# Spreading the last eight-block projections over more attention heads, and gating z in place

## The chip, the cores and the metric

One core of a Trainium2 chip. The metric is device time in microseconds (us). The kernel before takes 593.59 us, the median of three runs (592.86 to 594.03).

## What is computed

One layer of a hybrid block on x (1024 rows of 1024), all in float32: a normalised projection, a gated group A, a sparse-attention group B with eight heads, and an output projection added to x.

```python
h = rmsnorm(x, norm_gain); proj = h @ w_in
a_u, a_v, a_z, b_q, b_k, b_v, b_z, i_q, i_k, i_w = split_cols(proj, IN_SIZES)
ya = spatial_gating(a_u, a_v, ...)                      # group A
yb = sparse_attention(q, k, b_v, qi, ki, wi)            # top-256 keys per row, 8 heads of 64
oa = rmsnorm(ya per group);  ob = rmsnorm(yb per head)
mixed = concat[oa * silu(a_z), ob * silu(b_z)]
x = x + mixed @ w_out
```

## The kernel before

Float32 products are made from three matmuls of rounded parts (high by high, low by high, high by low). For each operand ScalarE (ACT) writes the high part and VectorE (DVE) the low part, the exact value less the high part. So one "block" of a projection, 128 rows of the contraction by 512 columns, is three matmuls on TensorE (PE).

Rows are worked in eight tiles t of 128. First come the projections chunk by chunk (`project`), the index scores and the threshold search. The chunk BZ (b_z) has eight units, one for each tile, of eight blocks each. Units 0 to 3 are made in the stage before the attention. Units 4 to 7, 32 blocks, are made inside it, as filling between the attention's dependent steps (`last_projections`).

The attention runs over 64 heads m = 8t + h. Each engine has its own program with one iteration for each head, and runs it strictly in order; semaphores tie them together. In iteration m:

- PE: in head h = 2 the transposes of the next tile's q; then the filling blocks of this head; `turn_y` in heads 1 and 5; in head 6 the two transposes `mT` of the finished tile; `pv` of the last pair of heads when m is even; `pT(m)`, the transposes of the probabilities; and `scores(m+2)`.
- ACT: `hi_mix` in head 6, `hi_q` in head 2, `copy_yT` in heads 0 and 4, then `hi_pT(m)`, `exps(m+1)`, and a weight block `hi_w` where one is due; in head 2 `y_square`.
- DVE: `y_rows`, `add_res`, `lo_mix`, `lo_q` in their heads; `bias_max(m+2)` and `lo_pT(m)`; `y_sums` in head 2, `mix_b` in head 4; a weight block `lo_w` where one is due; and one step of the late selection (`late`) in some heads.

How many filling blocks a head of PE gets is written out by hand: `STEPS_BZ` for the first heads, three in each of heads 0 to 9 and two in head 10. Heads 11 to 14 get none. From head 15 on the filling is the output projection of the tile before (`out_steps`), by `STEPS`: for tile 0 three blocks each in heads 15 and 16, two each in heads 17 to 20, one each in heads 21 and 22. The first eight blocks use the weight half O1, the last eight the half O2, and for tile 0 each waits for its own weight block (L1208).

When a BZ unit is complete (`last_units`: heads 2, 5, 7 and 10), ACT and DVE, at the start of their iteration, do `tanh_z` (ACT), `w_and`, that is one O1 weight block's high part (ACT), `twice_silu` (DVE) and `lo_w` (DVE, the low part). The rows then go to DRAM by `store_z` and come back by `load_z` when their tile is finished. The eight O2 weight blocks are made one in each head from `W_FROM`, which is the length of `STEPS_BZ`, 11: heads 11 to 18, at the end of ACT's iteration (L981) and of DVE's (L1753, after `mix_b` in head 4).

When a tile's rows yb are finished, POOL multiplies them by z into a separate tile `yz` (`finish_b`); DVE multiplies by the reciprocal norm (`mix_b`). `ysq` (the squares) and `yz` lie on the two buffers of `nat`, through which the BZ rows pass, so for tile 0 both wait until all z is stored. The SP queue loads z of tile t+1 after a wait, ahead of storing and reloading output tiles.

Lines used: PE blocks L1029 (projection) and L1195 (output), `scores` L1056 and L1057, `pv` L1165, `pT` L1150, `mT` L1188; ACT `tanh_z` L814, `hi_w` L727, `hi_q` L885, `hi_pT` L931, `exps` L915, `hi_mix` L958; DVE `twice_silu` L1631, `lo_w` L1335, `lo_q` L1638, `bias_max` L1657, `lo_pT` L1667, `y_rows` L1684, `lo_mix` L1705.

Of the kernel before, what the change touches and what calls it, by code (L numbers as in the profile page):

```python
# [34 lines left out]
F32 = mybir.dt.float32  # L35
# [5 lines left out]
ALU = mybir.AluOpType  # L41
# [3 lines left out]
P = 128  # L45
HALF = 64
BANK = 512
# [6 lines left out]
def hybrid_block(nc, x, norm_gain, w_in, sgu_norm_gain, sgu_w, sgu_b, q_norm_gain, k_norm_gain,  # L54
                 idx_k_norm_gain, branch_norm_gain, w_out, out):
    _, S, D = x.shape
    T = S // P
    KB = D // P
    G = sgu_w.shape[1]
    H = 8  # L60
    DH = q_norm_gain.shape[1]
    A_W = G * P
    B_W = H * DH
# [14 lines left out]
    KVI, IQ, BQ, AV, AU, AZ, BZ, O1, O2 = range(9)  # L78
# [18 lines left out]
    with ctx:  # L97
# [9 lines left out]
        top = [base]  # L107

        def place(name, shape, dt, at=None):
            n = size_of[dt]  # L110
            for s in shape[1:]:
                n *= s
            where = top[0] if at is None else at
            if at is None:
                top[0] = where + (n + 31) // 32 * 32
                assert top[0] <= nc.sbuf_usable_end, (name, top[0] - nc.sbuf_usable_end)
            return nc.alloc_sbuf_tensor_at(name, shape, dt, offset=where)
# [5 lines left out]
        stage = place("stage", [P, NSTAGE, BANK], F32)  # L123

        mixT_hi = place("mixT_hi", [P, KB, P], F32R, at=top[0] - 4 * NSTAGE * BANK)

# [25 lines left out]
        yb = [hi_f32[:, 4 * i:4 * i + 4, P * 4:P * 5] for i in range(2)]  # L154
# [29 lines left out]
        ident = place("ident", [P, P], F32)  # L184
        fold = place("fold", [P, DH], F32)
        nat = place("nat", [P, 2, BANK], F32)
        ysq = place("ysq", [P, B_W], F32, at=top[0] - 8 * BANK)
        yz = place("yz", [P, B_W], F32, at=top[0] - 4 * BANK)
        zone_k = top[0]
        kvi = place("kvi", [P, 2, N0], F32)  # L190
        khat = place("khat", [P, 2, 2, DH], F32)
# [181 lines left out]
        tp_slot = {key: n % 2 for n, key in enumerate(tp_plan)}  # L373


        STEPS_BZ = [3] * 10 + [2]
        assert sum(STEPS_BZ) == KB * (T - FREE)
        last_units = {}
        for m in range(len(STEPS_BZ)):
# [56 lines left out]
        def _(sp):  # L436
# [83 lines left out]
                        load_q(t)  # L520
            def load_z(t):
                if t >= 2:
                    sp.wait_ge(y_gated, t - 1)
                sp.dma_start(z_in[t % 2], z_dram[rows(t), :].rearrange("p (k c) -> p k c", c=P)
                             ).then_inc(z_loaded[t % 2], 16)

# [56 lines left out]
        def _(pool):  # L583
# [96 lines left out]
            def finish_b(t):  # L680

                pool.wait_ge(y_half, 2 * (t + 1))
                pool.wait_ge(z_loaded[t % 2], 16 * (t // 2 + 1))
                if t >= 1:
                    pool.wait_ge(mixB_done, t)
                else:
                    pool.wait_ge(z_stored[1], 16 * T // 2)
                pool.tensor_tensor(yz[:, :].rearrange("p (k c) -> p k c", c=P), yb[t % 2], z_in[t % 2],  # L688
                                   ALU.mult).then_inc(y_gated, 1)
                pool.wait_ge(y_ss, t + 1)  # L690
                pool.tensor_scalar(yr[:, :], yss[:, :], 1.0 / DH, EPS, ALU.mult, ALU.add).then_inc(y_step, 1)
                pool.wait_ge(y_step, 3 * t + 1)
                pool.tensor_tensor(yr[:, :], yr[:, :], nhalf[:, :], ALU.pow).then_inc(y_step, 1)
                pool.wait_ge(y_step, 3 * t + 2)

                factor = half_rstd[:, t:t + 1] if t >= FREE else 1.0
                pool.tensor_scalar(yr[:, :], yr[:, :], factor, 1.0, ALU.mult, ALU.mult).then_inc(y_step, 1)
# [6 lines left out]
        def _(act):  # L704
# [103 lines left out]
            def tanh_z(t):  # L808

                u = unit(BZ, t)  # L810
                act.wait_ge(proj_done, u + 1)
                act.wait_ge(half_rstd_ready, 1)
                act.wait_ge(z_stored[t % 2], 16 * (t // 2))
                act.activation(nat[:, u % 2, :], ps_proj[u % 2][:, :], ACT.Tanh,  # L814
                               scale=half_rstd[:, t:t + 1]).then_inc(z_tanh, 1)
# [39 lines left out]
            def w_and(c, t):  # L855
                hi_w(KB * (c + 1) + t)
# [52 lines left out]
            def exps(t, h):  # L909
                m = head_no(t, h)  # L910
                act.wait_ge(max_done, m + 1)
                if m >= 2 * H and h == 0:
                    act.wait_ge(rden_done, 2 * (t - 1))
                rows = probs[m % 2][:, 0:t + 1, :]
                act.activation(rows, rows, ACT.Exp,  # L915
                               bias=negmax[:, t % 2, h:h + 1], scale=-1.0,
                               accum_out=den[:, t % 2, h:h + 1]).then_inc(exp_done, 1)
# [25 lines left out]
            def y_square(t):  # L943
                act.wait_ge(y_half, 2 * (t + 1))
                if t > 0:
                    act.wait_ge(y_ss, t)
                else:
                    act.wait_ge(z_stored[0], 16 * T // 2)
                act.activation(ysq[:, :].rearrange("p (k c) -> p k c", c=P), yb[t % 2], ACT.Square).then_inc(y_sq, 1)

            def hi_mix(t):
# [11 lines left out]
            for t in range(T):  # L963
                for h in range(H):
                    m = head_no(t, h)
                    if m in last_units:
                        tanh_z(last_units[m])
                        w_and(BZ, last_units[m])
                    if h == MIX_AT and t > 0:
                        hi_mix(t - 1)  # L970
                    if h == Q_AT and t + 1 < T:
                        hi_q(t + 1)
                    if h == 0 and t > 0:
                        copy_yT(t - 1, 1)
                    if h == 4:
                        copy_yT(t, 0)
                    hi_pT(t, h)
                    if m + 1 < T * H:
                        exps(*divmod(m + 1, H))
                    if W_FROM <= m < W_FROM + KB:  # L980
                        hi_w(KB * O2 + m - W_FROM)  # L981
                    if h == 2 and t > 0:
                        y_square(t - 1)
# [294 lines left out]
        def _(dve):  # L1278
# [52 lines left out]
            def lo_w(n):  # L1331

                raw, gain, hi, lo = w_block(n)
                dve.wait_ge(w_hi_done, n + 1)
                dve.scalar_tensor_tensor(out=lo, in0=raw, scalar=gain, in1=hi.bitcast(F32), op0=ALU.mult,  # L1335
                                         op1=ALU.subtract).then_inc(w_lo_done, 1)
# [288 lines left out]
            def twice_silu(t):  # L1625


                u = unit(BZ, t)
                rows = nat[:, u % 2, :]
                dve.wait_ge(z_tanh, t - FREE + 1)  # L1630
                dve.scalar_tensor_tensor(out=rows, in0=rows, scalar=1.0, in1=ps_proj[u % 2][:, :],  # L1631
                                         op0=ALU.add, op1=ALU.mult).then_inc(proj_evac, 1)
# [56 lines left out]
            def mix_b(t):  # L1689
                dve.wait_ge(y_gated, t + 1)  # L1690
                dve.wait_ge(y_step, 3 * (t + 1))
                dve.tensor_tensor(yb[t % 2].rearrange("p k (a d) -> p k a d", d=DH),
                                  yz[:, :].rearrange("p (k a d) -> p k a d", a=2, d=DH),
                                  yr[:, :].rearrange("p (k a) -> p k a", a=2).unsqueeze(3).broadcast_to(
                                      [P, 4, 2, DH]), ALU.mult).then_inc(mixB_done, 1)

# [26 lines left out]
            for t in range(T):  # L1723
                for h in range(H):
                    m = head_no(t, h)
                    if m in last_units:
                        twice_silu(last_units[m])
                        lo_w(KB * O1 + last_units[m])
                    if h == YT_AT[0]:
                        y_rows(t, 0)  # L1730
                    if h == YT_AT[1] and t > 0:
                        y_rows(t - 1, 1)
                    if h == 1 and t > 1:
                        add_res(t - 2, 0)
                    if h == 6 and t > 1:
                        add_res(t - 2, 1)
                    if h == MIX_AT and t > 0:
                        lo_mix(t - 1, 0)
                        lo_mix(t - 1, 1)
                    if h == Q_AT and t + 1 < T:  # L1740
                        lo_q(t + 1)
                    if m + 2 < T * H:
                        if t < 4:
                            bias_max(*divmod(m + 2, H))
                    lo_pT(t, h)
                    if t >= 4 and m + 2 < T * H:
                        bias_max(*divmod(m + 2, H))
                    if h == 2 and t > 0:
                        y_sums(t - 1)
                    if h == 4 and t > 0:  # L1750
                        mix_b(t - 1)
                    if W_FROM <= m < W_FROM + KB:
                        lo_w(KB * O2 + m - W_FROM)  # L1753
                    if h in (1, 3, 7) or t >= 1 and h in (0, 6):
                        next(late, None)
# [36 lines left out]
```

## Time and profile before

| | |
|---|---|
| median of three runs | 593.59 us |
| the profiled execution, its time | 593.43 us |
| its span in the profile | 591.5 us |
| PE busy | 560.3 us (95% of the span) |
| DVE busy | 453.3 us (77%) |
| ACT busy | 382.7 us (65%) |
| POOL busy | 100.2 us (17%) |
| attention heads begin on PE | 320.7 us after the span's start |

The rows of a timeline give the start in us from the span's start, the duration, the engine, the line of the kernel, the operation, and the operands out<-in; in square brackets the engine's idle time before it and who released it. The program's names of tiles that share memory can be another tile's: `hi_f` and `lo_f` are the places of the high and low parts of x.

### The profile page before, as it was taken

The numbers are of one execution on the slowest core, as the hardware profiler recorded it, in microseconds if no ns is written. First come the engines' busy times: TensorE is split into PE (matmuls) and PEld (weight loads), VectorE is DVE, ScalarE is ACT, GpSimd is POOL, SyncE is SP. The second block draws the span as 40 slices with busy tenths as digits, with TensorE's granted clock in tenths as the row PEclk, the third lists the DMA queues.
The fourth block names the chain that finished last, engine by engine and source line by source line (L and its number), as shares of the span: only waits on it lengthen the run. The fifth ranks groups of instructions, "written<-read, shape, count | busy, mean of one in ns | idle before, by whom it ended". The sixth has DMA issues, their size and how long they took to land.

```text
span 591.5 us, 9077 instructions
## 1 busy us (share of the span) xinstructions
PE 560.3 (95%) x3038; PEld 476.9 (81%) x3038; DVE 453.3 (77%) x1198; ACT 382.7 (65%) x743; POOL 100.2 (17%) x172
## 2 busy tenths in 40 slices
PE   8999999999999999999997997999989899999987
PEld 7997888788788888888886876778878788888876
DVE  4885878998799999998893558878787878657631
ACT  5866677669998878897774546646545555555510
POOL 2750000124221134420000002012020010102020
PEclk9999999999999999999998996999989999999999
DMA  8723100112311112311112253020202011020122
GB/s 233 250 73 90 37 18 19 37 56 88 107 36 53 38 36 55 90 40 50 54 72 90 92 187 95 19 89 20 90 19 86 22 31 48 13 72 1 41 67 71
DMA packets 39981, 39.68 MB, mean 67 GB/s; under 512 B 6144, under 2 KB 28160, under 8 KB 39936
## 3 DMA queue, kind: packets, MB, share of 16 engines
q1 hardware_dynamic: 38896, 39.11, 22.0%
q8 instruction: 24, 0.39, 0.3%
q14 instruction: 21, 0.17, 0.1%
q10 hardware_dynamic: 1040, 0.00, 0.1%
HBM read 30.72 MB, written 8.39 MB: 66 GB/s over the span
## 4 chain that ended last, share of the span: by engine, by line
PE 82%; DVE 10%; ACT 4%; issue 3%; POOL 0%; DVEq 0%; POOLq 0%; ACTq 0%
PE ps_proj L1029 42%; PE ps_proj L1195 11%; PE ps_proj L1165 5%; PE ps_lg L1057 5%; PE ps_lg L1056 5%; PE ps_tp L1150 4%; PE ps_lg L1195 2%; DVE lo_f L1657 1%; PE ps_tp L1114 1%; DVE xT_lo L1667 1%; PE ps_lg L1006 1%; PE ps_tp L1188 1%; PE ps_tp L1046 1%; PE ps_tp L1178 1%; DVE xT_hi L1638 1%
## 5 line engine op out<-in xcount | busy, mean ns | idle before, releaser
L1029 PE MATMUL ps_proj<-w_hi,xT_hi 128*128 128x512 f32 (+1 forms) x432 | 165.0, 382 | 2.0 <-DVE w_lo L1335 2.0
L1029 PE MATMUL ps_proj<-w_lo,xT_hi 128*128 128x512 f32 (+1 forms) x432 | 161.6, 374 | 0.0
L1029 PE MATMUL ps_proj<-w_hi,xT_lo 128*128 128x512 f32 (+1 forms) x432 | 161.4, 374 | 0.0
L866 ACT ACTIVATE ps_lg<-score,cand 128x768 f32<-128x768 f32 (+2 forms) x96 | 96.1, 1001 | 11.1 <-DVE cand L1427 11.0
L1029 PEld LDWEIGHTS ps_proj<-w_hi,xT_hi 128*128 128x128 f32 x432 | 81.8, 189 | 15.0 <-DVE w_lo L1335 2.6
L1029 PEld LDWEIGHTS ps_proj<-w_lo,xT_hi 128*128 128x128 f32 x432 | 81.6, 189 | 15.0
L1029 PEld LDWEIGHTS ps_proj<-w_hi,xT_lo 128*128 128x128 f32 x432 | 81.9, 190 | 12.5
L931 ACT CAST xT_hi<-ps_tp 128x512 fp32r<-128x512 f32 (+3 forms) x96 | 43.8, 483 | 68.8 <-PE ps_tp L1150 68.6
L1667 DVE TENSOR_TENSOR xT_lo<-ps_tp,xT_hi 128x512 fp32r<-128x512 f32 (+3 forms) x96 | 50.8, 552 | 35.0 <-ACT xT_hi L931 34.7
L1150 PE MATMUL ps_tp<-ident,lo_f 128*128 128x128 f32 x288 | 44.9, 278 | 10.9 <-DVE hi_f L1684 5.8
L915 ACT ACTIVATE lo_f<-lo_f,negmax 128x128 f32<-128x128 f32 (+7 forms) x64 | 50.3, 785 | 1.6 <-DVE negmax L1657 1.4
L837 ACT ACTIVATE relu_sb<-ps_lg 128x384 f32<-128x384 f32 (+5 forms) x48 | 36.2, 759 | 18.5 <-PE ps_lg L1057 11.0
L1657 DVE CUSTOM_DVE_ANT_0 lo_f<-ps_lg,score 128x384 f32<-128x384 f32 (+5 forms) x48 | 42.4, 883 | 7.3 <-PE ps_lg L1057 7.0
L1150 PEld LDWEIGHTS ps_tp<-ident,lo_f 128*128 128x128 f32 x288 | 33.9, 145 | 16.0 <-DVE hi_f L1684 7.9
L1195 PE MATMUL ps_proj<-w_hi,mixT_hi 128*128 128x512 f32 x112 | 45.8, 409 | 0.9 <-DVE lo_f L1717 0.9
L1380 DVE SCALAR_TENSOR_TENSOR score<-relu_sb,idx_w,score 128x384 f32<-128x384 f32 (+5 forms) x42 | 39.9, 950 | 7.3 <-ACT relu_sb L837 4.9
L805 ACT ACTIVATE nat<-ps_proj,rstd_x 128x512 f32<-128x512 f32 x42 | 28.9, 688 | 25.2 <-PE ps_proj L1029 23.8
L1195 PE MATMUL ps_proj<-w_hi,xT_hi 128*128 128x512 f32 x112 | 44.4, 396 | 0.0
L1195 PE MATMUL ps_proj<-w_lo,mixT_hi 128*128 128x512 f32 x112 | 44.2, 395 | 0.0
L688 POOL TENSOR_TENSOR yz<-hi_f,lo_f 128x512 f32<-128x512 f32 x8 | 10.3, 1289 | 189.1 <-DVE hi_f L1684 143.3
L1056 PE MATMUL ps_lg<-k_hh,xT_hi 128*128 128x512 f32 (+3 forms) x96 | 38.4, 400 | 3.3 <-DVE xT_hi L1638 3.3
L1335 DVE SCALAR_TENSOR_TENSOR w_lo<-stage,g_in,w_hi 128x512 fp32r<-128x512 f32 x48 | 35.7, 748 | 5.5 <-ACT w_hi L727 5.2
(172 smaller groups left out, 1089.7 us busy)
## 6 DMA issues: line engine op xcount, KB each, us to landing
stage<-in_w_in_dram SPq DMA_DIRECT2D x48, 256.0 KB, 2.6
x_in<-in_x_dram SPq DMA_DIRECT2D x8, 512.0 KB, 5.7
lo_f<-in_x_dram SPq DMA_DIRECT2D x7, 512.0 KB, 4.0
out_dram<-lo_f SPq DMA_DIRECT2D x7, 512.0 KB, 3.5
q_scratch<-nat SPq DMA_DIRECT2D x8, 256.0 KB, 2.1
q_in<-q_scratch SPq DMA_DIRECT2D x8, 256.0 KB, 3.6
stage<-in_w_out_dram SPq DMA_DIRECT2D x8, 256.0 KB, 2.6
z_scratch<-nat SPq DMA_DIRECT2D x8, 256.0 KB, 2.0
```

The costliest lines, as they stand in the source:

```text
L837: act.activation(relu_sb[:, m % 2, 0:keys(t)], ps_lg[m % 2][:, 0:keys(t)], ACT.Relu).then_inc(relu_done, 1)
L866: act.activation(ps_lg[i % 2][:, 0:keys(t)], score[:, sc_off[t]:sc_off[t] + keys(t)], ACT.Sign, bias=cand[:, t:t + 1].bitcast(F32), scale= ...
L915: act.activation(rows, rows, ACT.Exp, bias=negmax[:, t % 2, h:h + 1], scale=-1.0, accum_out=den[:, t % 2, h:h + 1]).then_inc(exp_done, 1)
L931: act.copy(probsT(xT_hi, m)[:, blocks, 0:P], ps_tp[tp_slot[("p", t, h, g)]][:, 0:P * nb].rearrange("p (b s) -> p b s", b=nb)).then_inc(pT_ ...
L1029: mm = pe.matmul(ps_proj[u % 2][:, 0:n], a[:, k, rows], b[:, k, 0:n], start=(k == 0 and i == 0), stop=(k == KB - 1 and i == 2))
L1056: pe.matmul(bank[:, a:b], stack[:, h, :], hh[:, a:b], start=True, stop=False)
L1150: mm = pe.transpose(bank[:, P * (b % 4):P * (b % 4 + 1)], probs[m % 2][:, b, :], ident[:, :])
L1195: mm = pe.matmul(out_bank(t, n), a[:, k, :], b[:, k, :], start=(k == 0 and i == 0), stop=(k == KB - 1 and i == 2))
L1335: dve.scalar_tensor_tensor(out=lo, in0=raw, scalar=gain, in1=hi.bitcast(F32), op0=ALU.mult, op1=ALU.subtract).then_inc(w_lo_done, 1)
L1380: dve.scalar_tensor_tensor(out=row, in0=r, scalar=idx_w[:, t, h:h + 1], in1=row, op0=ALU.mult, op1=ALU.add).then_inc(score_acc, 1)
L1657: dve.tensor_tensor_reduce(probs[m % 2][:, 0:t + 1, :], blocks(ps_lg[m % 2][:, 0:keys(t)]), blocks(d), -(2.0 ** -(h + 1)), BIG, ALU.add, A ...
L1667: dve.tensor_tensor(probsT(xT_lo, m)[:, blocks, 0:P], ps_tp[tp_slot[("p", t, h, g)]][:, 0:P * nb].rearrange("p (b s) -> p b s", b=nb), pro ...
```

## The change

The last four BZ units are spread over heads 0 to 13: three blocks in head 0, two in each of heads 1 to 9, three in each of heads 10 to 12, two in head 13. Units are complete in heads 3, 7, 10 and 13. `tanh_z`, `w_and`, `twice_silu` and `lo_w` move from the start of the iteration to behind `exps` (ACT) and `lo_pT` and `bias_max` (DVE). `W_FROM`, the length of the list, becomes 14: the O2 weight blocks come in heads 14 to 21. POOL writes the gated rows over z itself (no `yz`), before its wait for `mix_b` of the tile before, and `load_z` waits for `mix_b` instead of POOL. `ysq` moves to the third slot of the weight stage, and its first use waits for the O1 blocks up to block 5.

```diff
+        ysq = place("ysq", [P, B_W], F32, at=top[0] - 4 * BANK)
-        ysq = place("ysq", [P, B_W], F32, at=top[0] - 8 * BANK)
-        yz = place("yz", [P, B_W], F32, at=top[0] - 4 * BANK)
...
-        STEPS_BZ = [3] * 10 + [2]
+        STEPS_BZ = [3] + [2] * 9 + [3] * 3 + [2]
...
             def load_z(t):
                 if t >= 2:
-                    sp.wait_ge(y_gated, t - 1)
+                    sp.wait_ge(mixB_done, t - 1)
...
+                pool.tensor_tensor(z_in[t % 2], yb[t % 2], z_in[t % 2], ALU.mult).then_inc(y_gated, 1)
+                pool.wait_ge(y_ss, t + 1)
                 if t >= 1:
                     pool.wait_ge(mixB_done, t)
-                else:
-                    pool.wait_ge(z_stored[1], 16 * T // 2)
-                pool.tensor_tensor(yz[:, :].rearrange("p (k c) -> p k c", c=P), yb[t % 2], z_in[t % 2],
-                                   ALU.mult).then_inc(y_gated, 1)
-                pool.wait_ge(y_ss, t + 1)
...
                 else:
-                    act.wait_ge(z_stored[0], 16 * T // 2)
+                    act.wait_ge(w_lo_done, KB * O1 + 6)
...
                     m = head_no(t, h)
-                    if m in last_units:
-                        tanh_z(last_units[m])
-                        w_and(BZ, last_units[m])
...
                         exps(*divmod(m + 1, H))
+                    if m in last_units:
+                        tanh_z(last_units[m])
+                        w_and(BZ, last_units[m])
...
-                                  yz[:, :].rearrange("p (k a d) -> p k a d", a=2, d=DH),
+                                  z_in[t % 2].rearrange("p k (a d) -> p k a d", d=DH),
...
-                    if m in last_units:
-                        twice_silu(last_units[m])
-                        lo_w(KB * O1 + last_units[m])
...
                         bias_max(*divmod(m + 2, H))
+                    if m in last_units:
+                        twice_silu(last_units[m])
+                        lo_w(KB * O1 + last_units[m])
```

## Rows read from the trace of the kernel before

**Rows 1.** Page, part 1: busy us, share and instructions of an engine.

```profile
PE 560.3 (95%) x3038; PEld 476.9 (81%) x3038; DVE 453.3 (77%) x1198; ACT 382.7 (65%) x743; POOL 100.2 (17%) x172
```

**Rows 2.** Windows: start:end, length; busy of PE, PEld, DVE, ACT, POOL; clock, DMA.

```profile
324.52:351.02 26.50, 25.65 (x140) 21.24 (x139) 15.26 (x45) 12.47 (x38) 0.00 (x0) 1.00 0.34 105
351.02:353.95 2.93, 2.81 (x18) 2.51 (x18) 1.50 (x4) 1.41 (x5) 0.00 (x0) 1.00 1.06 368
353.95:367.59 13.64, 9.26 (x42) 8.32 (x41) 11.81 (x26) 9.78 (x24) 3.32 (x4) 0.64 0.40 122
```

**Rows 3.** Timeline of PE, end of head 10 to first block of head 15.

```profile
353.80 0.28 PE L1057 MATMUL ps_lg<-k_ll,xT_hi 128*128 128x256 f32 x1
357.05 0.41 PE L1150 MATMUL ps_tp<-ident,lo_f 128*128 128x128 f32 x2 [2.96 <-DVE xT_hi L1638]
359.02 0.58 PE L1165 MATMUL ps_lg<-xT_hi,v_hl 128*128 128x256 f32 x1 [1.33 <-DVE xT_lo L1667]
...
367.59 0.63 PE L1195 MATMUL ps_proj<-w_hi,mixT_hi 128*128 128x512 f32 x1
```

**Rows 4.** Timelines of ACT and DVE, the finished unit in head 10.

```profile
353.19 0.69 ACT L814 ACTIVATE nat<-ps_proj,half_rstd 128x512 f32<-128x512 f32 x1 [1.52 <-PE ps_proj L1029]
353.77 0.71 ACT L727 ACTIVATE w_hi<-stage,g_out 128x512 fp32r<-128x512 f32 x1
354.38 1.38 ACT L885 ACTIVATE xT_hi<-ps_tp,gq 64x512 fp32r<-64x512 f32 x2
...
353.98 0.69 DVE L1631 SCALAR_TENSOR_TENSOR nat<-nat,ps_proj 128x512 f32<-128x512 f32 x1 [1.45 <-ACT nat L814]
354.59 0.74 DVE L1335 SCALAR_TENSOR_TENSOR w_lo<-stage,g_out,w_hi 128x512 fp32r<-128x512 f32 x1
355.36 1.53 DVE L1638 SCALAR_TENSOR_TENSOR xT_hi<-ps_tp,gq,xT_hi 64x512 fp32r<-64x512 f32 x2
```

**Rows 5.** Chain of work in order of time: three blocks of head 1.

```profile
324.68 2.13 PE ps_proj L1029 x9
```

**Rows 6.** Timelines: DVE in heads 7 and 14, ACT in head 14, POOL.

```profile
346.53 1.48 DVE L1482 TENSOR_TENSOR_SCAN rank<-eq 128x640 f16<-128x640 int8 x1
...
365.65 1.49 DVE L1705 TENSOR_TENSOR xT_hi<-ps_tp,mixT_hi 128x512 fp32r<-128x512 f32 x2
...
365.04 0.58 ACT L958 CAST mixT_hi<-ps_tp 128x512 fp32r<-128x512 f32 x1 [0.21 <-PE ps_tp L1188]
...
356.99 1.28 POOL L688 TENSOR_TENSOR yz<-hi_f,lo_f 128x512 f32<-128x512 f32 x1 [45.74 <-DMA z_scratch<-nat]
```

**Rows 7.** Timeline of PE: starts of heads 20, 21 and 22, and `pv` in head 20.

```profile
383.62 0.40 PE L1195 MATMUL ps_proj<-w_hi,mixT_hi 128*128 128x512 f32 x1
...
386.14 0.39 PE L1165 MATMUL ps_proj<-xT_hi,v_hl 128*128 128x256 f32 x1 [0.97 <-DVE xT_lo L1667]
...
387.64 0.40 PE L1195 MATMUL ps_proj<-w_hi,mixT_hi 128*128 128x512 f32 x1
...
389.86 0.40 PE L1195 MATMUL ps_proj<-w_hi,mixT_hi 128*128 128x512 f32 x1
```

**Rows 8.** Timelines of DVE and ACT, ends of heads 18 and 19.

```profile
384.39 0.74 DVE L1335 SCALAR_TENSOR_TENSOR w_lo<-lo_f,g_out,w_hi 128x512 fp32r<-128x512 f32 x1
...
385.53 0.56 DVE L1667 TENSOR_TENSOR xT_lo<-ps_tp,xT_hi 128x384 fp32r<-128x384 f32 x1
...
383.66 0.46 ACT L931 CAST xT_hi<-ps_tp 128x384 fp32r<-128x384 f32 x1
384.02 0.62 ACT L915 ACTIVATE lo_f<-lo_f,negmax 128x384 f32<-128x384 f32 x1
```

**Rows 9.** Windows at a granted clock near one half, columns as in rows 2.

```profile
357.80:368.00 10.20, 8.89 (x37) 8.18 (x38) 8.26 (x20) 6.60 (x19) 2.51 (x4) 0.50 0.25 70
432.90:436.30 3.40, 2.94 (x12) 2.44 (x11) 3.25 (x7) 2.03 (x4) 0.53 (x1) 0.51 0.27 77
```

**Rows 10.** Timeline of PE: the idle time ahead of the second of them.

```profile
432.12 0.33 PE L1150 MATMUL ps_tp<-ident,lo_f 128*128 128x128 f32 x1 [1.69 <-DVE hi_f L1684]
```

## The prediction

> **What bounds the kernel now.** I read the page first: PE is busy 95% of the span, 560.3 us [rows 1], so a change pays only where PE waits or runs at a low clock. The view by windows, cut at the starts of heads on PE, shows where that is. In heads 1 to 9 PE works 25.65 of 26.50 us at full clock, and head 10 is as dense. In heads 11 to 14, which have no filling blocks, PE is busy 9.26 of 13.64 us, and the granted clock is 0.64 of full [rows 2]. The timeline names the waits there: 2.96 us before the transposes of head 11 and 1.33 us in head 12 [rows 3]. The first comes from head 10: ACT does `tanh_z` and a weight block ahead of `hi_q`, and DVE does 0.69 + 0.74 us ahead of `lo_q` of 1.53 us [rows 4]; head 11's transposes need the bank that `lo_q` empties.
>
> **Heads 1 to 14, PE's work.** The change moves nine blocks from heads 1 to 9 into heads 10 to 13; the number of blocks stays. Three blocks take 2.13 us [rows 5], one 0.71 with its start, 0.69 in a run. Heads 1 to 14 take 43.07 us before: 324.52 to 367.59 [rows 2, 3]. Without waits, at full clock, heads 1 to 10 need 26.50 − 0.85 + 2.93 = 28.6 us. The 9.26 busy us of heads 11 to 14 lie nearly all at half clock [rows 2, 9]; at full clock they are about 4.8 (an estimate). So PE needs 33.4 us, and 9.7 us is the most that can be saved here.
>
> **What waits take its place.** (1) With two blocks a head of PE takes about 2.1 us, and DVE is no longer far ahead. In head 7 it now has its usual pair of steps (about 0.8 us; 0.56 is one of them at a greater width [rows 8]), `twice_silu` 0.69, `lo_w` 0.74 and a scan of 1.48 [rows 4, 6]: 3.7 us. It runs some 1.6 us late, and PE waits in heads 9 and 10 for banks that DVE empties: +1.8 us, between 0.5 and 3. (2) Head 14 has no blocks. `hi_mix` of tile 0 (L954) waits for the last O1 low half, now the last step of DVE's head 13. From the transposes of head 13 the path is `hi_pT` 0.4, `exps` 0.6, `tanh_z` 0.69, `hi_w` 0.71, `lo_w` 0.74, `hi_mix` 0.58, `lo_mix` 0.75 (half of 1.49) [rows 4, 6, 8], 4.5 us, against some 1.8 us of PE's own work (scores, `mT`, `pv`; a whole head with a block is 2.22 [rows 7]): +2.7 us, between 1.5 and 3.5. Sum for heads 1 to 14: −9.7 + 1.8 + 2.7 = −5.2; following the order head by head I come to −5.6. I take −5.4, between −8 and −3. The clock falls, I think, after wait (2), as it did after a wait of 1.69 us [rows 9, 10]. The slow stretch there lasted 3.4 us, and one like it costs at most 1.7 us; before, the first 0.4 us of head 15 was slow too: +1.3, between 0 and 1.7.
>
> **The O2 weight blocks, which move by three heads.** This is the part that decides. They are made in heads 14 to 21 now, one a head, while the heads that use them stay: blocks 0 and 1 in head 18, 2 and 3 in head 19, 4 and 5 in head 20, 6 in head 21, 7 in head 22. Block 4 is made in head 18, 5 in 19, 6 in 20, 7 in 21. PE starts a head with these blocks and DVE ends a head with the low half, so the last three have no slack at all. In the times of before:
> - Head 20 starts at 383.62 [rows 7]. Head 18's low half ends at 384.39 + 0.74 = 385.13 [rows 8]: PE waits 1.5 us, does block 4 until 385.9. Head 19's low half can start only after DVE's step that ends at 386.09 [rows 8] and ends at 386.8: PE waits 0.9 us, ends block 5 at 387.5. The rest of the head took 387.64 − 386.14 = 1.5 us [rows 7], so head 21 starts at 389.0 instead of 387.64; the 0.97 us that `pv` waited before [rows 7] is swallowed.
> - Head 21: its block needs the low half from the end of head 20. After the transposes, which end some 0.45 us before the head does, follow `hi_pT` 0.46, `exps` 0.62, `hi_w` 0.71, `lo_w` 0.74 [rows 4, 8], about 2.8 us with the read-out and hand-overs. PE waits 2.4 us, until 391.4. Its head's work is 389.86 − 387.64 = 2.22 us [rows 7]: 393.65.
> - Head 22 likewise: it waits 2.35 us and its block starts at 396.0, not 389.86 [rows 7].
>
> Sum: +6.1 us, between 4.5 and 7. These waits, 7.15 us in 12.4 us, are closer together than the one behind which the clock fell to half [rows 9, 10]. How much more they cost is not in the trace of before: nothing, if the clock stays, up to 5 us, if the 5.3 us of work in heads 20 to 22 doubles. I take +2.5, half, since the only long slow stretch before, 357.8 to 368.0, was one of short waits too [rows 9].
>
> The Trainium skill, "TensorE: Matmul & The Clock Gate", section "Why this matters for your kernels", warns only against idle gaps longer than any that I work out here. By it the clock would stay up in heads 14 to 22 and the sum would be 3.8 us less; the row with 1.69 us speaks against it.
>
> **The other edits** I cost at nothing. POOL's product (1.28 us) no longer waits 45.74 us for z to be stored [rows 6]; it is followed by the norm steps, which wait for `y_sums`, and `mix_b` comes two heads later. If that cover were gone, its 1.28 us would be the price. It reads and writes z's place, DVE reads it there: 0 to 0.1 us for each of eight `mix_b`, nearest row the 0.69 of L1631 [rows 4], beside PE's blocks. `load_z` waits for `mix_b` in head 4 rather than for POOL in head 1 or 2; behind it on SP stand a load of q that is used about two tiles on, and a store whose data come in head 6; z itself is needed in the next tile's end. The loads of the O2 weights follow unit 6, complete in head 10 instead of 7, four heads ahead of their use as before. The q load behind unit 5 is followed by its transposes two heads later: 0 to 1 us, mostly inside wait (1). `y_square` of tile 0 waits for O1 block 5 of head 7, done by head 10.
>
> **Sum.** The profiled execution took 593.43 us (span 591.5 and 1.93 around it), 0.16 below the median. −5.4 + 1.3 + 6.1 + 2.5 = +4.5: **597.9 us**. From head 23 on the same work follows, on a PE that hardly waits, so nothing gives the loss back.
>
> **Rivals.**
> - *The O2 waits don't bind* (faster). If ACT and DVE run their head's end before PE asks, because PE is late anyway, blocks 4 to 7 cost nothing and heads 1 to 14 count alone: 593.43 − 5.4 + 1.3 = 589.3 us. For it: DVE was idle at times in heads 20 to 22. Against: the low half comes by program order after the transposes of the same head, and PE has only scores between. It decides from the point where the way from `pT` to the low half is shorter than the scores, 0.45 us, and it is 2.8. Chance 0.18, including larger gains in heads 1 to 14.
> - *The clock stays at full* (no change). The waits come, but no slow stretch: 593.43 − 5.4 + 6.1 = 594.1 us, or 592.5 with the upper gains. Chance 0.14. The rule of the Trainium skill above would give this.
> - *DVE becomes the bound in heads 7 to 13* (slower still). Late by a head, it eats the gain: −3 at least, with 5 us of slow clock: 593.43 − 3 + 1.7 + 6.1 + 5 = 603.2 us. Chance 0.08. That the spreading does nothing would be its extreme; against it, the four empty heads at a clock of 0.64 are filled for certain.
>
> **How the numbers follow.** The forecast, waits with some slow clock, 595 to 601, has 0.60. About 0.2% (1.2 us) is what a measurement can tell from no change. Faster 0.18, within 0.2% 0.14, slower 0.60 + 0.08 = 0.68. The range 591.0 to 603.0 leaves out most of the first rival below and half of the last above, less than 0.2.
>
> **What would show it.** Right: head 15 begins some 5.5 us earlier (about 362); in heads 9 and 10 waits on DVE; in head 14 one of 2 to 3 us; at the output blocks of heads 20, 21 and 22 PE waits for DVE's `lo_w` (L1335), about 1.5, 0.9, 2.4 and 2.35 us, and the clock drops near there; behind head 23 a shift of about +4.5 us. Wrong: no wait of L1195 on `lo_w`; a start of head 15 before 359 or after 365; or a clock of 1.0 through heads 14 to 23.

## The result and the profile after

The changed kernel takes 599.35 us, the median of four runs (598.80 to 602.11), against 593.62 us for the kernel before: 1.0104 times, with a 95% interval of 1.0074 to 1.0134 (the ratio is estimated from all runs; the two medians alone give 1.0097). It is slower by 5.7 us. The profiled execution took 599.53 us (span 597.6), 6.10 us more than the one of before. The code lost four lines above the engines' programs, so L1195 of before is L1191 here, and L1335 is L1331.

Page, part 1, and two rows of part 5 of the kernel after (a group's busy time, the mean of one in ns, the idle time before it and what ended most of it):

```profile
PE 561.4 (94%) x3038; PEld 477.2 (80%) x3038; DVE 454.2 (76%) x1198; ACT 382.6 (64%) x743; POOL 100.2 (17%) x172
...
L1191 PE MATMUL ps_proj<-w_hi,mixT_hi 128*128 128x512 f32 x112 | 46.1, 412 | 7.3 <-DVE w_lo L1331 6.4
...
L683 POOL TENSOR_TENSOR lo_f<-hi_f,lo_f 128x512 f32<-128x512 f32 x8 | 10.3, 1285 | 187.6 <-DVE hi_f L1680 187.6
```

The work of each engine is that of before [rows 1]. What is new is the 6.4 us that the output blocks wait for the low halves of their weights. The windows by stretch, cut at heads 1, 11, 15, 20 and 23 (columns as in rows 2):

```profile
325.56:351.48 25.92, 24.43 (x133) 20.98 (x134) 17.44 (x49) 13.12 (x41) 1.27 (x1) 0.92 0.19 61
351.48:365.07 13.59, 11.22 (x67) 9.59 (x65) 9.53 (x23) 8.30 (x22) 2.04 (x3) 0.95 0.73 231
365.07:381.90 16.83, 15.39 (x83) 12.89 (x82) 14.18 (x34) 10.11 (x23) 1.28 (x1) 0.94 0.17 49
381.90:401.23 19.33, 12.98 (x57) 10.69 (x56) 10.46 (x22) 7.32 (x18) 2.47 (x3) 0.74 0.14 41
401.23:597.60 196.37, 182.54 (x1120) 157.81 (x1118) 132.07 (x244) 94.12 (x192) 21.00 (x24) 1.00 0.16 48
```

Heads 11 to 14 hold eight more blocks (the ninth that moved is in head 10) and run at a clock of 0.95, where they had none and a clock of 0.64 [rows 2]. The same two windows of the kernel before, heads 15 to 19 and heads 20 to 22:

```profile
367.59:383.62 16.03, 14.66 (x84) 12.55 (x84) 14.08 (x34) 10.10 (x23) 1.29 (x1) 0.98 0.07 18
383.62:393.80 10.18, 8.73 (x56) 7.34 (x56) 8.25 (x19) 5.11 (x14) 2.47 (x3) 1.00 0.08 23
```

Heads 15 to 19 take 0.80 us more, nearly all of it busy time at the slow clock behind head 14. Heads 20 to 22 took 10.18 us before at full clock. Now they take 19.33 us, of which PE is busy 12.98, at a clock of 0.74: of the 9.15 us more, 4.90 are idle (6.35 instead of 1.45) and 4.25 are busy. PE's timeline gives the waits one by one:

```profile
344.88 0.41 PE L1146 MATMUL ps_tp<-ident,lo_f 128*128 128x128 f32 x2 [0.60 <-DVE xT_lo L1663]
346.42 0.98 PE L1042 MATMUL ps_tp<-ident,q_in 128*128 128x128 f32 x4 [0.89 <-DVE hi_f L1680]
...
363.97 0.66 PE L1146 MATMUL ps_tp<-ident,lo_f 128*128 128x128 f32 x2 [2.08 <-DVE xT_hi L1701]
...
365.07 0.63 PE L1191 MATMUL ps_proj<-w_hi,mixT_hi 128*128 128x512 f32 x1
...
383.46 0.50 PE L1191 MATMUL ps_proj<-w_hi,mixT_hi 128*128 128x512 f32 x1 [1.40 <-DVE w_lo L1331]
385.07 0.50 PE L1191 MATMUL ps_proj<-w_hi,mixT_hi 128*128 128x512 f32 x1 [0.64 <-DVE w_lo L1331]
389.81 0.50 PE L1191 MATMUL ps_proj<-w_hi,mixT_hi 128*128 128x512 f32 x1 [2.39 <-DVE w_lo L1331]
395.35 0.80 PE L1191 MATMUL ps_proj<-w_hi,mixT_hi 128*128 128x512 f32 x1 [1.93 <-DVE w_lo L1331]
```

The wait of 2.96 us ahead of head 11 [rows 3] is gone. In its place stand two short waits in heads 9 and 10, one of 2.08 us in head 14, and the four at blocks 4 to 7 of the half O2. The last four rows are blocks 4 and 5 of head 20, block 6 of head 21 and block 7 of head 22.

The same stretches, from the starts of instructions in the two timelines (first scores; first output block, which is head 15; last O2 block of tile 0, in head 22; first block of head 23; end of span), in us:

| stretch | before | after | difference |
|---|---|---|---|
| start of the span to the first scores | 319.56 | 320.84 | +1.28 |
| first scores to head 15 | 48.03 | 44.23 | −3.80 |
| head 15 to the last O2 block | 22.27 | 30.28 | +8.01 |
| that block to head 23 | 3.94 | 5.88 | +1.94 |
| head 23 to the end | 197.74 | 196.40 | −1.34 |
| sum (the spans) | 591.54 | 597.63 | +6.09 |

The first row is not the change's: the program ahead of the first scores is the same in both; in the nine profiles of this study the first scores begin between 319.2 and 322.3 us. Whether the last row is the change's is not shown; it is taken up in the last section.

### The profile page after: what moved, and what is told of

Its sections match the earlier page's. It is cut to its first block, busy times and chain, and to the rows that moved or that the text cites. A ratio compares the mean times of both kernels' runs of the same rounds, so it can differ in the third digit from the quotient of the medians.

```text
span 597.6 us, 9084 instructions
## 1 busy us (share of the span) xinstructions
PE 561.4 (94%) x3038; PEld 477.2 (80%) x3038; DVE 454.2 (76%) x1198; ACT 382.6 (64%) x743; POOL 100.2 (17%) x172
## 4 chain that ended last, share of the span: by engine, by line
PE 80%; DVE 10%; ACT 5%; issue 3%; DMA 1%; POOL 0%; DVEq 0%; SPq 0%; POOLq 0%; ACTq 0%
PE ps_proj L1025 41%; PE ps_proj L1191 12%; PE ps_proj L1161 5%; PE ps_lg L1053 5%; PE ps_lg L1052 5%; PE ps_tp L1146 4%; PE ps_lg L1191 2%; PE ps_tp L1110 1%; DMA stage<-in_w_in_dram 1%; DVE xT_lo L1663 1%; DVE lo_f L1653 1%; PE ps_tp L1174 1%; PE ps_tp L1042 1%; PE ps_tp L1184 1%; DVE w_lo L1331 1%
## 5 line engine op out<-in xcount | busy, mean ns | idle before, releaser
L1191 PE MATMUL ps_proj<-w_hi,mixT_hi 128*128 128x512 f32 x112 | 46.1, 412 | 7.3 <-DVE w_lo L1331 6.4
L1191 PE MATMUL ps_proj<-w_hi,xT_hi 128*128 128x512 f32 x112 | 44.6, 398 | 0.0
L1191 PE MATMUL ps_proj<-w_lo,mixT_hi 128*128 128x512 f32 x112 | 44.5, 397 | 0.0
L683 POOL TENSOR_TENSOR lo_f<-hi_f,lo_f 128x512 f32<-128x512 f32 x8 | 10.3, 1285 | 187.6 <-DVE hi_f L1680 187.6
L1331 DVE SCALAR_TENSOR_TENSOR w_lo<-stage,g_in,w_hi 128x512 fp32r<-128x512 f32 x48 | 35.8, 749 | 7.3 <-ACT w_hi L723 7.0
```

Of the source, the lines that this page charges most:

```text
L1191: mm = pe.matmul(out_bank(t, n), a[:, k, :], b[:, k, :], start=(k == 0 and i == 0), stop=(k == KB - 1 and i == 2))
```

## The experiments

All times are medians, and each ratio is to runs of the kernel before on the same chip in the same session (593.76 us in the first four, 593.97 us in the last three).

**The O2 weights one head earlier.** All of the change, but the O2 blocks in heads 13 to 20.

```diff
-        W_FROM = len(STEPS_BZ)
+        W_FROM = len(STEPS_BZ) - 1
```

> The changed kernel (599.35 us) with the O2 weight blocks in heads 13 to 20 instead of 14 to 21; nothing else differs. Theory (the loss sits in the waits of output blocks 4 to 7 for their weights, and in the slow clock behind them): with one head of slack blocks 6 and 7 no longer wait, block 4 doesn't, block 5 at most 0.8 us, and the slow stretch behind head 22 goes. Head 15 starts as in the changed kernel; heads 15 to 22 take 22 to 23 us as in the kernel before, not 30.3. Time 599.35 - 8 = 591 to 592 us, below the kernel before. Rival (DVE is behind in these heads anyway, through the z path and the late selection): the waits turn up under other lines, heads 15 to 22 stay above 28 us, time within 1.5 us of 599.35.

Measured: 591.01 us, ratio 0.9962 (0.9938 to 0.9985). Head 15 to the last O2 block takes 23.39 us instead of 30.28. Two waits for a weight are left: 0.70 us at block 5 in head 20, which the expectation named, and 0.19 us at block 7 in head 22, which it did not. PE's timeline:

```profile
365.05 0.66 PE L1146 MATMUL ps_tp<-ident,lo_f 128*128 128x128 f32 x2 [2.08 <-DVE xT_hi L1701]
...
384.54 0.51 PE L1191 MATMUL ps_proj<-w_hi,mixT_hi 128*128 128x512 f32 x1 [0.70 <-DVE w_lo L1331]
...
389.54 0.50 PE L1191 MATMUL ps_proj<-w_hi,mixT_hi 128*128 128x512 f32 x1 [0.19 <-DVE w_lo L1331]
```

One number, moved by one, is worth some 8 us and turns the change into a gain. The rival falls.

**The O2 weights in pairs.** All of the change, but two O2 blocks in each of heads 14 to 17.

```diff
-                    if W_FROM <= m < W_FROM + KB:
-                        lo_w(KB * O2 + m - W_FROM)
+                    if W_FROM <= m < W_FROM + KB // 2:
+                        for k in range(2):
+                            lo_w(KB * O2 + 2 * (m - W_FROM) + k)
```

(and the same for `hi_w`)

> The changed kernel with two O2 weight blocks in each of heads 14 to 17 instead of one in each of heads 14 to 21. Theory (waits for weights are the loss): no output block waits for its weight; the price is 1.4 us more DVE work in each of heads 14 to 17, where PE has two or three blocks a head: 0 to 2 us of new waits there. Time 590.5 to 593. Rival (no slack on DVE in heads 14 to 17): the new waits there are as large as the old ones, above 5 us, time 596 or more.

Measured: 590.79 us, ratio 0.9958 (0.9940 to 0.9975). No block waits for a weight. The price of the denser DVE work shows at the transposes of q in head 18, which waited 1.38 us in the changed kernel and wait 2.04 us here; a clock of 0.64 follows. PE's timeline, and a window (columns as in rows 2):

```profile
374.20 0.63 PE L1043 MATMUL ps_tp<-ident,q_in 128*128 128x128 f32 x4 [2.04 <-DVE hi_f L1681]
...
374.20:379.00 4.80, 4.79 (x21) 4.08 (x22) 4.63 (x12) 1.37 (x2) 1.22 (x1) 0.64 0.01 3
```

The theory holds, and the size of the price too.

**The kernel before with the O2 weights late.** Nothing of the change but the three heads of delay.

```diff
-        W_FROM = len(STEPS_BZ)
+        W_FROM = len(STEPS_BZ) + 3
```

> The kernel before with the O2 weight blocks in heads 14 to 21 alone; the projections stay in heads 0 to 10. Theory: heads 20, 21 and 22 wait for the weights as in the changed kernel, 1.4, 0.6, 2.4 and 1.9 us, and a slow clock follows; DVE and ACT are freer in heads 11 to 13, which have no filling blocks, worth 0 to 1 us. Time 593.6 + 7 to 9 = 600.5 to 602.5 us. Rival (the waits bind only because the changed kernel comes to these heads earlier): less than 2 us slower than before.

Measured: 601.88 us, ratio 1.0135 (1.0106 to 1.0164). PE's timeline:

```profile
385.51 0.49 PE L1195 MATMUL ps_proj<-w_hi,mixT_hi 128*128 128x512 f32 x1 [1.41 <-DVE w_lo L1335]
387.11 0.79 PE L1195 MATMUL ps_proj<-w_hi,mixT_hi 128*128 128x512 f32 x1 [0.64 <-DVE w_lo L1335]
393.33 0.50 PE L1195 MATMUL ps_proj<-w_hi,mixT_hi 128*128 128x512 f32 x1 [2.39 <-DVE w_lo L1335]
399.41 0.49 PE L1195 MATMUL ps_proj<-w_hi,mixT_hi 128*128 128x512 f32 x1 [2.00 <-DVE w_lo L1335]
```

The same four waits, to some hundredths of a us, in a kernel that has nothing else of the change. So the loss is that of the delayed weights alone, 8.1 us here, and it doesn't depend on when PE comes to head 15.

**The memory edits alone.** The kernel before with z gated in place, the squares in the weight stage, and the later load of z.

```diff
+                pool.tensor_tensor(z_in[t % 2], yb[t % 2], z_in[t % 2], ALU.mult).then_inc(y_gated, 1)
...
-                    sp.wait_ge(y_gated, t - 1)
+                    sp.wait_ge(mixB_done, t - 1)
```

> The kernel before with only the edits of memory: POOL multiplies in place over z, the squares lie in the weight stage, the z load waits for mix_b. Theory: POOL's first product comes earlier and nobody waited for it; each mix_b as long as before, 0.68 us. Time 593.6 within 0.6 us. Rival (reading z's place, strided, or the later z loads cost time on DVE): 594.5 or more, with a longer mix_b or a wait of POOL for z.

Measured: 593.76 us, ratio 1.0007 (0.9990 to 1.0024). `mix_b`, groups by line, before and in this kernel:

```profile
L1692 DVE TENSOR_TENSOR hi_f<-yz,yr 128x512 f32<-128x512 f32 x8 | 5.5, 684 | 1.5 <-POOL yr L697 1.5
```

```profile
L1688 DVE TENSOR_TENSOR hi_f<-lo_f,yr 128x512 f32<-128x512 f32 x8 | 5.5, 685 | 1.5 <-POOL yr L693 1.5
```

684 and 685 ns: the edits cost nothing that the interval shows. Their use, by the program, is that BZ units may end after head 12, since tile 0 no longer waits until all z is stored; no run has late units without them.

**The unit's end first in the head again.** All of the change, but `tanh_z`, `w_and`, `twice_silu` and `lo_w` at the start of the iteration.

```diff
                     m = head_no(t, h)
+                    if m in last_units:
+                        twice_silu(last_units[m])
+                        lo_w(KB * O1 + last_units[m])
```

(and the same on ACT, with both taken out behind)

> The changed kernel (599.35 us) with tanh, silu and the O1 weight block at the start of the head again, all else as changed. Theory: in a head where a unit ends with the first or last of its blocks, ACT stands waiting for PE ahead of hi_pT and exps, as before; in head 10 hi_q comes behind it again, so head 11 waits for lo_q, about 1 us of the 2.96 us, since its three blocks lie beside it. Head 14 gains, since the last low half is ready earlier: its wait of 2.08 us falls to 1 or less. Together 598 to 601 us; the O2 waits stay. Rival (the move to the end carries the gain of heads 1 to 14): 602 or more.

Measured: 597.80 us, ratio 1.0063 (1.0044 to 1.0083), slightly below the expected range. PE's timeline:

```profile
351.90 0.41 PE L1146 MATMUL ps_tp<-ident,lo_f 128*128 128x128 f32 x2 [0.92 <-DVE xT_hi L1634]
...
359.71 0.66 PE L1184 MATMUL ps_tp<-ident,y_a 128*128 128x128 f32 x4 [1.49 <-DVE hi_f L1680]
...
361.92 0.41 PE L1146 MATMUL ps_tp<-ident,lo_f 128*128 128x128 f32 x2 [0.34 <-DVE xT_hi L1701]
```

A window of the same profile, from head 9 to the end of head 14 (columns as in rows 2):

```profile
343.00:362.50 19.50, 16.46 (x101) 13.76 (x99) 15.06 (x35) 10.89 (x28) 3.33 (x4) 1.00 0.54 176
```

Head 11 waits 0.92 us for `lo_q`, as expected. The wait of 2.08 us in head 14 has become one of 1.49 at its start, since `y_rows` now comes behind silu and the weight, and one of 0.34 for `lo_mix`: more than the 1 us expected. Of the waits of heads 9 and 10, 0.18 us is left, and the clock is 1.00. First scores to head 15 takes 42.36 us here, against 44.23 in the changed kernel. So with the blocks spread, moving the unit's end to the end of the head isn't where a gain comes from. The two ratios, 1.0063 and 1.0104, have intervals that overlap; that the move costs something is not settled.

**The unit's end last in the head, without the spreading.** The memory edits and the new order, with the blocks and the O2 weights as before.

```diff
-        STEPS_BZ = [3] + [2] * 9 + [3] * 3 + [2]
+        STEPS_BZ = [3] * 10 + [2]
```

> The kernel before with the memory edits and with tanh, silu and the O1 weight block at the end of the head; the blocks stay three a head in heads 0 to 9 and two in head 10, the O2 weights in heads 11 to 18. Theory: the wait of 2.96 us ahead of head 11 comes from tanh and silu in front of hi_q and lo_q in head 10; it falls to about 1 us, but heads 11 to 14 still have no blocks and the clock still falls: 591.5 to 593.5 us. Rival (it is the missing blocks, not the order): within 0.6 us of 593.7.

Measured: 591.02 us, ratio 0.9956 (0.9934 to 0.9978), a little more gain than expected. PE's timeline:

```profile
353.36 0.44 PE L1146 MATMUL ps_tp<-ident,lo_f 128*128 128x128 f32 x2 [0.85 <-ACT lo_f L911]
...
356.61 0.39 PE L1161 MATMUL ps_lg<-xT_hi,v_hl 128*128 128x256 f32 x1 [2.56 <-DVE xT_lo L1663]
```

Of the 2.96 us ahead of head 11, 0.85 are left; but silu, the weight and `y_sums` now stand ahead of head 11's `lo_pT`, and the `pv` of head 12 waits 2.56 instead of 1.33 us [rows 3]. First scores to head 15 takes 45.24 us instead of 48.03. This order alone, without a block moved, gains as much as the first experiment, in which the blocks are spread as well. By the profiles, one for each kernel, the spreading with the old order did more for this stretch: 42.36 us in the experiment before. With both it took 44.23, 45.29 and 42.48 us (the changed kernel and the first two experiments). Spreading with the old order and the O2 weights in time was not run.

**The O1 weights earlier too.** The first experiment, with the last four O1 blocks in heads 0, 4, 6 and 12.

```diff
+        O1_AT = {0: 4, 4: 5, 6: 6, 12: 7}
...
                         twice_silu(last_units[m])
-                        lo_w(KB * O1 + last_units[m])
+                    if m in O1_AT:
+                        lo_w(KB * O1 + O1_AT[m])
```

(and the same on ACT)

> The kernel of the first experiment (O2 weights in heads 13 to 20, 591.0 us) with the last O1 weight blocks in heads 0, 4, 6 and 12 instead of 3, 7, 10 and 13. Theory: the wait of 2.08 us in head 14 is hi_mix waiting for the O1 low half of head 13; with it in head 12 the wait falls below 0.7 us and the slow clock behind it goes, worth 2 to 3 us: 588 to 589.5 us. Rival (head 14, without blocks, waits for the chain of probabilities anyway): 590.5 to 591.5.

Measured: 589.02 us, ratio 0.9912 (0.9878 to 0.9946): below both kernels. PE's timeline and windows (columns as in rows 2):

```profile
357.36 0.66 PE L1186 MATMUL ps_tp<-ident,y_a 128*128 128x128 f32 x4 [0.92 <-DVE hi_f L1682]
360.51 0.41 PE L1148 MATMUL ps_tp<-ident,lo_f 128*128 128x128 f32 x2 [1.28 <-DVE xT_hi L1703]
...
350.00:361.10 11.10, 8.78 (x57) 7.39 (x56) 8.27 (x20) 6.24 (x17) 2.04 (x3) 1.00 0.83 262
361.10:366.00 4.90, 4.90 (x25) 4.07 (x25) 4.17 (x11) 2.93 (x8) 0.00 (x0) 1.00 0.69 207
```

First scores to head 15 takes 41.33 us, the least of all. The mechanism was only half right. With the O1 half out of the way, head 14 still waits 0.92 us for `y_rows` and 1.28 us for `lo_mix`, where less than 0.7 us was expected: without blocks it waits for the next thing on its way. But in this profile the clock stays at 1.00 behind these two, where it fell behind the single wait of 2.08 us.

## Why the prediction was right, step by step

- **Heads 1 to 14.** Forecast −5.4 and +1.3 for a slow clock, −4.1. Measured are −3.56 in heads 1 to 14 (39.51 us instead of 43.07) and +0.80 in heads 15 to 19, where the slow clock behind head 14 runs on: −2.76, so 1.3 us of the gain is missing. The waits were right: those in heads 9 and 10 were put at 1.8 us and are 0.60 + 0.89; the one in head 14 was put at 2.7 and is 2.08. The slow clock came twice, though: behind head 14, as said, and behind the two short waits too, which I had not counted. These two slow stretches, and that of heads 21 and 22, as windows of the kernel after:

```profile
346.50:349.50 3.00, 3.00 (x10) 2.51 (x11) 2.93 (x6) 1.37 (x2) 1.12 (x1) 0.51 0.02 5
363.60:366.60 3.00, 2.63 (x8) 2.37 (x9) 2.11 (x6) 1.48 (x4) 0.00 (x0) 0.50 0.73 210
391.00:401.00 10.00, 8.07 (x33) 7.07 (x33) 4.19 (x8) 3.19 (x7) 0.00 (x0) 0.50 0.26 76
```

- **The O2 weights.** Forecast waits 1.5, 0.9, 2.4 and 2.35 us, measured 1.40, 0.64, 2.39 and 1.93. With the slow clock behind them, the third window above, the forecast was +6.1 + 2.5 = 8.6 us. Measured are 9.15 us in heads 20 to 22. Each wait was right within half a us, but together they were put too high: +4.90 us of idle time instead of 6.1. The slow clock was put too low: +4.25 us of busy time instead of 2.5. I had let it act only on the 5.3 us of work up to block 7; it fell behind the wait of 2.39 us in head 21 and lasted to the end of head 22, whose work behind the start of block 7 takes 5.88 us instead of 3.94. For block 6 I named ACT's steps as the way that ends last. DVE's own ends with it. The chain of work of the kernel after, from the scores of head 20:

```profile
387.46 0.35 DVE lo_f L1653
388.03 0.47 DVE xT_lo L1663
388.50 0.53 DVE hi_f L1688
389.02 0.74 DVE w_lo L1331
389.81 0.97 PE ps_proj L1191 x3
```

  `bias_max`, `lo_pT` and `mix_b` stand ahead of the low half, and ACT's high half, started at 388.24 and 0.72 long, was ready at 388.96, hardly before. For block 7 the chain goes through ACT, as forecast (390.95 to 395.31 us: transposes, `hi_pT`, `exps`, `hi_w`, `lo_w`).
- **The other edits** were put at nothing and cost nothing that can be told from noise (1.0007, 0.9990 to 1.0024).
- **Not in the sum:** +1.28 us ahead of the first scores and −1.34 us behind head 23. They nearly cancel. Head 0 with −0.24 us isn't in it either.
- **The sum.** The profiled execution moved by 6.1 us, not 4.5. The number is nearer than its terms, and that is luck: the slow clock was put at 3.8 us and took some 7.2 (an estimate: 4.25, 0.7 in heads 15 to 19, and 35.65 busy us in heads 1 to 14 less the 33.4 that PE needs at full clock), while the waits were put at 4.3 us (9.7 − 5.4) and 6.1 and took 3.9 (39.51 − 35.65) and 4.9.
- **The signs.** Head 15 begins at 365.07 us, just past the 365 that I had named as a sign of being wrong. Of that, 1.28 us is the later start of the first scores; counted from them head 15 begins 3.80 us earlier, where I had said some 5.5. The waits and the fall of the clock came where they were named.
- **The rivals.** "The O2 waits don't bind" priced that case at 589.3 us; with most of the waits taken away the kernel takes 591.01 and 590.79. "The clock stays at full" falls by the window at 0.50. "DVE becomes the bound" was there with 1.49 us, not more. What I hadn't seen is that the new order of a unit's end gains alone (0.9956) what order and spreading gain together once the weights are in time (0.9962 and 0.9958): the two don't add up, and both shorten the wait of 2.96 us ahead of head 11.

## What to carry to other kernels

Where a schedule is written out as lists, look for every number that hangs on a list's length: here the weights of the next stage moved with it, and their users didn't. A producer at the end of one engine's iteration and a consumer at the start of another's next iteration have no slack at all; the wait is the whole way through the iteration less what the consumer does meanwhile, and here one iteration of lead left 0.89 us of the 6.36. Filling work put into an empty stretch and a better order of steps can shorten the same wait, and then their gains don't add up: try each alone. Whether the new order with the O1 weights early, but without the spreading, would do as well as the last experiment was not run.

## What the runs showed of the hardware

**Two engines on one port.** POOL's product comes some 10 us earlier in the changed kernel, and there it meets a step of the selection on DVE that reads two operands from on-chip memory (SBUF). That step took 0.81 us before, at 351.72, with POOL idle. Timelines of the kernel after:

```profile
346.35 1.27 POOL L683 TENSOR_TENSOR lo_f<-hi_f,lo_f 128x512 f32<-128x512 f32 x1 [33.83 <-DVE hi_f L1680]
...
346.86 1.44 DVE L1483 SCALAR_TENSOR_TENSOR gt<-gt,eq 128x640 int8<-128x640 int8 x1
```

The DVE step begins while POOL's runs and ends 0.68 us after POOL's end (347.62). The Trainium skill, "SBUF — State Buffer", section "Who interferes with whom", says that a DVE instruction with two SBUF inputs contends with a GpSimd instruction that reads SBUF, and calls the port pair that the two engines share an exclusive lock. The trace agrees, with 0.6 us more for this one step. In all seven kernels with the memory edits the step meets POOL's product, takes 1.32 to 1.46 us and ends 0.68 or 0.69 us after the product; in the two without them it takes 0.81 us. It is no part of the waits in heads 9 and 10, the second of which ends at 346.42, before the step begins, and PE's next wait is one of 0.24 us in head 14. So I had put the product's move at nothing without seeing this, and for PE it is nothing.

**The clock after the same wait.** The wait of 1.69 us near 432 us, behind which the clock fell before [rows 9, 10], is there in the kernel after, and the clock doesn't fall. PE's timeline and a window:

```profile
439.59 0.33 PE L1146 MATMUL ps_tp<-ident,lo_f 128*128 128x128 f32 x1 [1.67 <-DVE hi_f L1680]
...
439.60:445.00 5.40, 4.94 (x32) 4.37 (x33) 4.77 (x8) 2.76 (x6) 1.29 (x1) 1.00 0.01 2
```

Head 23 to the end of the span takes 197.4 to 197.9 us in the five profiles in which the clock fell there, and 196.4 to 196.6 us in the four in which it didn't. So a wait of this length cost some 1.2 us more or not. The four are the changed kernel, the two others with the O2 weights in heads 14 to 21, and the memory edits alone. All three kernels that wait four times for O2 weights are among them, so it is not shown that the change has no part in it; but the memory edits alone, without such waits, kept the clock too. The short waits in heads 9 and 10 are as uneven: behind 0.60 and 0.89 us the clock was 0.51 in the changed kernel, and behind 0.60 and 0.88 us it was 0.53 with the O2 weights one head earlier (347.5 to 350.5), but behind 0.60 and 0.89 us it was 1.00 with the O2 weights in pairs (345.1 to 348.1). The waits of 2.08 us in head 14 and 2.39 us in head 21 were followed by a slow clock in the changed kernel. The Trainium skill, "TensorE: Matmul & The Clock Gate", section "Why this matters for your kernels", warns only against longer gaps than any of these; the windows at 0.50 and 0.51 speak against it. Why the clock fell in one execution and not in another is left open.
